# Gate-up product in bf16 parts, one head at a time, in the transposes' bank

**Profiler page.** The page is one execution under the profiler, slowest core; times in us unless marked ns, Lnnn a source line. Parts: engine busy times, 40 slices in busy tenths (PEclk is TensorE's granted clock), DMA queues, the critical chain, the costliest instruction groups (busy, mean ns, idle before and its releaser), DMA issues.

```text
span 763.2 us, 16402 instructions; the slowest of 8 cores (760.3 to 763.2 us)
## 1 busy us (share of the span) xinstructions
PE 700.3 (92%) x6336; PEld 550.3 (72%) x6336; DVE 425.0 (56%) x666; ACT 275.4 (36%) x419; POOL 187.7 (25%) x152
## 2 busy tenths in 40 slices
PE   1638699999999999999999999999999999999993
PEld 0527588888888888868878759687587776886961
DVE  5446567676767676636443555255544545544454
ACT  3123344444444443345232532315423254232321
POOL 3033102021303030311051322413315033160420
PEclk9959999999999999999999999999999999999998
DMA  9999623349623233399982013130030210301112
GB/s 203 201 221 215 144 81 101 90 101 188 141 91 96 69 97 96 88 185 180 175 163 53 15 56 99 43 118 20 30 125 15 84 42 15 125 15 58 69 70 109
DMA packets 33102, 77.94 MB, mean 102 GB/s; under 512 B 4593, under 2 KB 7153, under 8 KB 33026
## 3 DMA queue, kind: packets, MB, share of 16 engines
q1 hardware_dynamic: 22050, 55.37, 24.4%
q0 software_dynamic: 10976, 21.53, 18.7%
HBM read 71.41 MB, written 17.56 MB: 117 GB/s over the span
## 4 chain that ended last, share of the span: by engine, by line
PE 83%; DMA 5%; DVE 4%; issue 4%; ACT 3%; SPq 1%; POOL 0%; DVEq 0%; POOLq 0%; ACTq 0%
PE bigB L264 29%; PE bigA L264 27%; PE bigA L274 7%; PE bigB L274 6%; PE ps L315 2%; DMA ws<-w_units 2%; PE pk L327 2%; DMA r<-r 1%; PE tp L338 1%; PE bigA L380 1%; DMA ro<-ro 1%; DVE r L635 1%; PE ps L469 1%; PE tp L492 1%; PE ps L471 1%
## 5 line engine op out<-in xcount | busy, mean ns | idle before, releaser
L264 PE MATMUL bigB<-hR,ws 128*128 128x256 bf16 x1600 | 186.2, 276 | 0.0
L264 PE MATMUL bigA<-hR,ws 128*128 128x256 bf16 x1472 | 171.1, 275 | 6.1 <-DMA ws<-w_units 4.4
L264 PEld LDWEIGHTS bigB<-hR,ws 128*128 128x128 bf16 x1600 | 156.2, 99 | 22.9 <-issue 3.6
L264 PEld LDWEIGHTS bigA<-hR,ws 128*128 128x128 bf16 x1472 | 143.5, 99 | 27.0 <-issue 8.6
L1058 ACT ACTIVATE ra<-ps 128x1024 bf16<-128x1024 f32 x60 | 61.3, 1021 | 82.0 <-PE ps L315 82.0
L1287 POOL TENSOR_TENSOR ra<-r 128x1024 bf16<-128x1024 f32 x16 | 37.6, 2348 | 152.4 <-DMA r<-r 141.1
L264 PE MATMUL bigB<-GR,ws 128*128 128x256 bf16 x544 | 63.8, 277 | 1.4 <-DVE GR L812 1.0
L264 PEld LDWEIGHTS bigB<-GR,ws 128*128 128x128 bf16 x544 | 53.6, 99 | 10.3 <-issue 3.5
L715 DVE TENSOR_TENSOR ra<-ra,maskF 128x1024 bf16<-128x1024 bf16 x60 | 54.0, 900 | 11.9 <-ACT ra L1058 11.8
L264 PE MATMUL bigA<-GR,ws 128*128 128x256 bf16 x480 | 54.9, 273 | 1.3 <-DVE GR L823 0.8
L264 PEld LDWEIGHTS bigA<-GR,ws 128*128 128x128 bf16 x480 | 46.4, 98 | 8.1 <-issue 2.8
(11 more groups left out here) (165 smaller groups left out, 1030.9 us busy)
## 6 DMA issues: line engine op xcount, KB each, us to landing
ws<-w_units POOLq DMA_DIRECT2D x18, 1024.0 KB, 16.4
x<-x SPq DMA_DIRECT2D x27, 512.0 KB, 4.1
r<-r SPq DMA_DIRECT2D x64, 128.0 KB, 2.3
out<-x SPq DMA_DIRECT2D x15, 512.0 KB, 3.2
hscr<-hR SPq DMA_DIRECT2D x8, 512.0 KB, 3.8
yscr<-ys SPq DMA_DIRECT2D x16, 256.0 KB, 3.2
hR<-hscr SPq DMA_DIRECT2D x8, 512.0 KB, 4.4
ys<-yscr SPq DMA_DIRECT2D x16, 256.0 KB, 2.6
```

The source lines that it names most:

```text
L264: m = e.matmul(p[:, c * 256:(c + 1) * 256], lhsT=w[:, k, c * 128:(c + 1) * 128], rhs=src[:, k, :], start=(k == 0), stop=(k == 7))
```

**Old kernel.**

- time, median of 3 runs: 765.95 us (765.53 to 766.55)
- the profiled execution's own time: 764.77 us
- its span, slowest core: 763.2 us
- TensorE matmul busy: 700.3 us (92%)
- VectorE busy: 425.0 us (56%)
- ScalarE busy: 275.4 us (36%)
- GpSimd busy: 187.7 us (25%)
- share of the chain that ended last: TensorE, DMA, VectorE: 83%, 5%, 4%
- granted TensorE clock, mean of each core: 0.975 to 0.981

**Task.**

```python
gk = jnp.einsum('btr,re->bte', b_low, b_gate_up[layer]) + b_gate_bias[layer]   # rank 16 -> 4 heads x 128
log_a = jax.nn.log_sigmoid(gk.astype(jnp.float32)) / GATE_TAU
o_b = gated_linear_attention(b_q..., b_k..., b_v..., log_a...)
# there: b = cumsum(log_a) in a chunk; q_e = q * exp(b); k_e = k * exp(-b); att = causal(q_e k_e^T);
#        o = att v + q_e state; state is decayed and gains k^T v
```

**Modification.** The float32 gate-up product of two heads becomes a bf16 product of one head. The projection's weights are repeated six times and the gate's weights six times (the bias three times), and VectorE turns the copies into bf16 parts (leading, middle and last) on 99 rows, so that one product sums the six pairs of parts. It is written to `tp`, not to the large banks. The projections `LOW` of the second pass move to the end of the group before. The keys of both blocks of a group are transposed together and copied by one ScalarE instruction. The scans, `ln` and the exponentials move within their engines' programs.

```diff
@@ -52,12 +52,8 @@
             o += [("Q", 2), ("KV", 1), ("GA", 0), ("Q", 3), ("MA", 0), ("GA", 1), ("MA", 1)]
             continue
         o.append(("GA", 2 * g))
-        if last:
-            o.append(("GK", 0))
         if g:
             o.append(("YA", 2 * g - 2))
-        if last:
-            o.append(("GK", 1))
...
     for g in range(NG):
-        logs = g % 2 == 1 and g < NG - 1
         o.append(("YB", 2 * g - 2) if g else ("YA", 2 * NG - 2))
-        if logs:
-            o.append(("LOW", (g + 1) // 2))
         o.append(("GB", 2 * g))
-        if logs:
-            o.append(("GK", g + 1))
         o.append(("GB", 2 * g + 1))
-        if logs:
-            o.append(("GK", g + 2))
         o.append(("YB", 2 * g - 1) if g else ("YA", 2 * NG - 1))
         o += [("MB", 2 * g), ("MB", 2 * g + 1)]
         if g < NG - 1:
             o += [("V", 2 * g + 2), ("V", 2 * g + 3)]
         if g:
             o += [("OUT", 2 * g - 2), ("OUT", 2 * g - 1)]
+        if g % 2 == 0 and g < NG - 2:
+            o.append(("LOW", g // 2 + 1))
         if g < NG - 1:
             o += [("QE", g + 1), ("KE", g + 1)]
...
-        blT = sb("blT", [32, 512], F32)
+        lowf = sb("lowf", [96, 512], F32)
+        lowm = sb("lowm", [128, 512], BF16)
+        lows = sb("lows", [128, 512], BF16)
+        gups = sb("gups", [128, 512], BF16)
...
             def claim_tp(freed_by, count):
 
-                if tp_freed[0] is not None and tp_freed[0] != ("v_oT", tp_freed[0][1]) or freed_by == "a_kT":
+                if tp_freed[0] is not None and tp_freed[0] != ("v_oT", tp_freed[0][1]) or freed_by in ("a_kT", "a_gk"):
                     e.wait_ge(s[tp_freed[0][0]], tp_freed[0][1])
                 tp_freed[0] = (freed_by, count)
...
-                        m = e.matmul(bank(u)[0:16, t * 256:(t + 1) * 256], lhsT=wlow[:, k, :], rhs=hr(2 * lb + t, True)[:, k, :],
+                        m = e.matmul(bank(u)[0:96, t * 256:(t + 1) * 256], lhsT=wlow[:, k, :], rhs=hr(2 * lb + t, True)[:, k, :],
                                      start=(k == 0), stop=(k == 7))
                 m.then_inc(s["p_LOW"], 1)
...
-            def GK(i):
-                u = ("GK", i)
-                if i % 2 == 0:
-                    e.wait_ge(s["v_low"], i // 2 + 1)
-                claim(u)
-                for hh in range(2):
-                    h = 2 * (i % 2) + hh
-                    m = e.matmul(bank(u)[:, hh * 512:(hh + 1) * 512], lhsT=gup_sb[0:17, h * 128:(h + 1) * 128], rhs=blT[0:17, :],
-                                 start=True, stop=True)
-                m.then_inc(s["p_GK"], 1)
+            def GK(lb, h):
+
+                i = 4 * lb + h
+                if h == 0:
+                    e.wait_ge(s["v_low"], lb + 1)
+                claim_tp("a_gk", i + 1)
+                e.matmul(tpf[:], lhsT=gups[0:99, h * 128:(h + 1) * 128], rhs=lows[0:99, :], start=True, stop=True
+                         ).then_inc(s["p_GK"], 1)
...
-            def kT(n):
-                claim_tp("a_kT", n + 1)
-                for h in range(4):
-                    m = e.transpose(out=tp8[:, h, :], in_=KE[:, h, tok(n % 2)], identity=ident[:])
+            def kT(g):
+                claim_tp("a_kT", g + 1)
+                for b in range(2):
+                    for h in range(4):
+                        m = e.transpose(out=tp8[:, 4 * b + h, :], in_=KE[:, h, tok(b)], identity=ident[:])
                 m.then_inc(s["p_kT"], 1)
...
                         if last:
-                            GK(1)
+                            GK(0, 0)
...
                             GA(0)
+                        if last:
+                            GK(0, 1)
...
                         if last:
                             V(0)
+                            GK(0, 2)
...
+                        if last:
+                            GK(0, 3)
...
-                if logs:
-                    LOW((g + 1) // 2)
+                lb = (g + 1) // 2
                 att(n0)
-                kT(n0)
+                kT(g)
                 GB(2 * g)
                 o(n0)
                 inc(n0, 0)
                 if logs:
-                    GK(g + 1)
+                    GK(lb, 0)
                 GB(2 * g + 1)
                 inc(n0, 1)
                 if logs:
-                    GK(g + 2)
+                    GK(lb, 1)
                 if g:
                     YB(2 * g - 1)
                 else:
                     YA(2 * NG - 1)
                 att(n1)
-                kT(n1)
+                if logs:
+                    GK(lb, 2)
                 MB(2 * g)
                 o(n1)
                 inc(n1, 0)
+                if logs:
+                    GK(lb, 3)
                 MB(2 * g + 1)
                 inc(n1, 1)
                 obT(n0)
@@ -610,6 +610,8 @@
                 obT(n1)
                 if g:
                     OUT(n0 - 1)
+                if g % 2 == 0 and g < NG - 2:
+                    LOW(g // 2 + 1)
                 if nxt:
                     QEp(g + 1)
                     KEp(g + 1)
...
             def low(lb):
                 e.wait_ge(s["p_LOW"], lb + 1)
                 if lb > 0:
-                    e.wait_ge(s["p_GK"], 2 * lb)
-                e.tensor_copy(out=blT[0:16, :], in_=bank(("LOW", lb))[0:16, 0:512]).then_inc(s["v_low"], 1)
+                    e.wait_ge(s["p_GK"], 4 * lb)
+                x_ = bank(("LOW", lb))[0:96, 0:512]
+                e.tensor_copy(out=lows[0:96, :], in_=x_).then_inc(s["v_spl"], 1)
+                e.wait_ge(s["v_spl"], 3 * lb + 4)
+                e.scalar_tensor_tensor(out=lowf[:], in0=lows[0:96, :], scalar=part_low[0:96, 0:1], in1=x_, op0=ALU.mult, op1=ALU.add
+                                       ).then_inc(s["v_spl"], 1)
+                e.wait_ge(s["v_spl"], 3 * lb + 5)
+                e.tensor_copy(out=lowm[0:96, :], in_=lowf[:]).then_inc(s["v_spl"], 1)
+                e.wait_ge(s["v_spl"], 3 * lb + 6)
+                e.scalar_tensor_tensor(out=lows[0:96, :], in0=lowm[0:96, :], scalar=part_low[0:96, 1:2], in1=lowf[:],
+                                       op0=ALU.mult, op1=ALU.add).then_inc(s["v_low"], 1)
+
+            def gup_parts():
+
+                e.wait_ge(s["dgup"], 16)
+                e.tensor_copy(out=gups[0:99, :], in_=gup_sb[:]).then_inc(s["v_spl"], 1)
+                e.wait_ge(s["v_spl"], 1)
+                e.scalar_tensor_tensor(out=gup_sb[:], in0=gups[0:99, :], scalar=part_gup[0:99, 0:1], in1=gup_sb[:],
+                                       op0=ALU.mult, op1=ALU.add).then_inc(s["v_spl"], 1)
+                e.wait_ge(s["v_spl"], 2)
+                e.tensor_copy(out=lowm[0:99, :], in_=gup_sb[:]).then_inc(s["v_spl"], 1)
+                e.wait_ge(s["v_spl"], 3)
+                e.scalar_tensor_tensor(out=gups[0:99, :], in0=lowm[0:99, :], scalar=part_gup[0:99, 1:2], in1=gup_sb[:],
+                                       op0=ALU.mult, op1=ALU.add).then_inc(s["v_gup"], 1)
...
-                    e.wait_ge(s["p_kT"], 2 * g)
+                    e.wait_ge(s["p_att"], 2 * g)
+                    e.wait_ge(s["p_kT"], g)
...
@@ -968,8 +990,15 @@
                         h(2 * g + 4)
                     elif sl == 6 and 2 * g + 5 < NBLK:
                         var(2 * g + 5)
-                    elif last and sl in (4, 5, 6):
-                        scan(0, sl - 4)
+                    elif last and sl == 0:
+                        low(0)
+                    elif last and sl == 7:
+                        scan(0, 3)
+                    if last and sl == 6:
+                        scan(0, 0)
+                        scan(0, 1)
+                    if g == 4 and sl == 3:
+                        gup_parts()
...
-                if logs:
-                    low(lb)
...
-                if logs:
-                    scan(lb, 0)
-                    scan(lb, 1)
                 inc(n1, 0)
                 var_o(n1)
-                if logs:
-                    scan(lb, 2)
-                    scan(lb, 3)
                 inc(n1, 1)
                 ob(n1)
                 obT(n0)
+                if logs:
+                    for hh in range(4):
+                        scan(lb, hh)
                 if g:
                     c_add(n0 - 2)
                     c_var(n0 - 2)
                 obT(n1)
                 if g:
                     c_add(n0 - 1)
+                if g % 2 == 0 and g < NG - 2:
+                    low(g // 2 + 1)
+                if g:
                     c_fin(n0 - 2)
                     c_var(n0 - 1)
...
-            def kT(n):
-                e.wait_ge(s["p_kT"], n + 1)
-                if n >= 2:
-                    e.wait_ge(s["p_inc"], 2 * (n - 1))
-                e.activation(out=KTOK[n % 2], in_=tp8[:, 0:4, :], func=AF.Copy).then_inc(s["a_kT"], 1)
+            def kT(g):
+                e.wait_ge(s["p_kT"], g + 1)
+                if g > 0:
+                    e.wait_ge(s["p_inc"], 4 * g)
```

(101 more changed lines are left out.)

**Predicted.** TensorE, 92% busy and nearly gapless from slice 8 to 38, was taken as the bound. It gains 15.3 + 1.5 - 4.8 = 12.0 us, 1 us comes back: 766.0 - 11.0 = 755.0 us, range 751.5 to 758.5 us.

**Effect.** Run time went down by 1.2%.

The changed kernel took 754.8 to 757.9 us (median 756.2 us of three compared runs) against 765.5 to 766.6 us. The ratio is 0.9875, with a 95% interval of 0.9853 to 0.9897: 9.6 us less. A fourth run of 829.8 us, in which the granted TensorE clock of cores 0 to 3 was only 0.86 to 0.89, is left out, as are all runs disturbed in this way.

A forecast was written before the change was run, and what follows sets the result against it.

The forecast's parts named there:

- TensorE bounds the kernel there: Slice 8 to slice 38: TensorE is nearly gapless, 92% busy over the span; time spared moves the end unless waits replace it.
- The float32 products hold 15.3 us: Gate-up product on TensorE: one pair of heads holds it for 1.91 us, eight pairs 15.3 us in all.
- 0.3 us for one bf16 product: Gate-up product in bf16: 0.22 us each in a batch, estimated 0.3 us alone with bank change and wait, 4.8 us for sixteen.
- Waits of 0.5 us in three groups go: Product after a group's second pair waits 0.52 us for VectorE over the big banks; counted 0.5 us in three groups, 1.5 us.
- 1 us for all that comes back: Allowance of 1 us for transposes' waits for exponentials, later scans, and added VectorE steps.
- the transposes' waits: Last group of the first half: heads share the attention transposes' bank, so some transposes wait for a ScalarE exponential; within 1 us.
- the VectorE steps fall mostly in idle time: Three more steps per low-rank result and four in the first half for splitting weights fall mostly in idle time; within 1 us.
- The scans: Last group of the first half: scans, 1.6 us each, end later, close to when second-half queries and keys need them.
- the rival: Each of sixteen products waits about 0.75 us for the exponential, 12 us in all; time stays about 767 us; chance of same 0.03.

**Why the prediction came out right, and where its sum was off.**

The forecast was 755.0 us, from 766.0 us less 11.0; measured was a ratio of 0.9875 (0.9853 to 0.9897), 9.6 us less, with a median of 756.2 us and runs from 754.8 to 757.9 us.

**The main cause.** A float32 product of two heads, 512 columns each, held TensorE for 2.00 us in a stretch where TensorE hardly ever waits. The bf16 product of one head on 99 rows holds it for 0.22 us. Eight pairs became sixteen products: 12.5 us less. This gain is kept only together with the moves, above all because the product left the two large PSUM banks. With the bf16 parts alone, the product still taking turns in the large banks, the kernel took 764.2 us (ratio 0.9984): TensorE then waited 0.8 and 2.0 us in each group with a gate-up product for ScalarE (1.02 us) and VectorE (1.22 us) to read the bank that it needed next, which the long float32 product had covered, and once on each core the granted clock fell to 0.50 behind such a wait, which cost 1.67 us. With the moves alone and float32 operands the kernel took 766.6 us (ratio 1.0007). Added up from TensorE's timelines from the first low-rank projection on, the bf16 parts alone are worth 1.1 us (2.7 us without the fall of the clock), the moves alone cost 1.6 us, and the two together bring 9.9 us.

The Trainium skill, "FP8 and Floating Point Precision", section "TensorE Precision Notes", says that true FP32 takes four passes through the array. The trace agrees in cost: 1.91 us for two heads are 4.3 times the 0.44 us of two in bf16, though it shows two records to a head and not four. "Perfetto Trace Analysis" of the Trainium skill, section "Optimizing Tensor Performance", advises to rotate independent products through different PSUM banks so that reading one out overlaps the next; the 2.0 us wait here shows that a product of 0.44 us in the rotation leaves too little to overlap with.

**Step by step.**

- TensorE bounds the kernel there, so what it is spared moves the end: right. In every run the kernel's time followed what TensorE's timeline gained or lost, to within 1.4 us.
- The float32 products hold 15.3 us: a little low. The prediction counted 1.91 us for a pair and left out 0.09 us that pass before it starts; it was 16.0 us.
- 0.3 us for one bf16 product, an estimate: too high; it was 0.22 us, even alone between other products, and 3.5 us instead of 4.8 us for the sixteen.
- Waits of 0.5 us in three groups go: right, 1.5 us.
- 1 us for all that comes back: this is the term that was mis-sized. It was about 4.8 us. Two attention transposes waited 0.33 and 1.02 us for the exponential, the second because it stood behind another ScalarE instruction of 1.02 us; a dense product waited 0.84 us for the projection's bank, which the program hands back only after the fourth VectorE step, though the last two no longer read it (they ended 1.4 us after the second, so handing it back there might save this wait; not run); two waited 0.64 and 0.98 us for the scaled queries behind those steps; groups without a gate-up product grew by 0.1 to 0.2 us, 0.5 us in all; and a first-pass product waited 0.52 us for VectorE, which had been busy without a gap since it began to split the weights; this wait stands on all cores of every kernel that splits them and on none of the others.
- The prediction named the transposes' waits and said that the VectorE steps fall mostly in idle time. The second failed. VectorE is only 57% busy, but the steps run where a result is due: with one step instead of four, which leaves out the middle and last parts, TensorE's timeline was 2.85 us shorter and the kernel took 753.1 us; with the projections of the second pass put back behind the first product of their own group it was 2.15 us shorter and the kernel took 753.7 us. The scans, which it expected to end close to the first queries, brought no wait.

With the measured terms the sum is 12.5 + 1.5 - 4.8 = 9.2 us, close to the 9.6 us measured. Three terms missed, two in the kernel's favour (0.7 and 1.3 us) and one against it (3.8 us), and partly cancelled: that the forecast came within 1.4 us is in part luck.

**What failed in the rival.** A wait of 0.75 us at each of the sixteen products for the exponential that frees the transposes' bank, which would have kept the time at 767 us, did not come: none of the products waited, and behind only two of the sixteen did the next transposes wait, both in the first pass, since in the second 3.5 us of dense products lie between one use of the transposes' bank and the next.

**What stays open.** The keys' transposes for two blocks at once were not undone by themselves; that they cause the 0.1 to 0.2 us in groups without a gate-up product is likely (all four kernels with these transposes show it, also the one with the projections put back, and the one with the bf16 parts alone does not), but not shown. Nor does a run tell whether the bank alone, without this and the other moves, would have kept the gain; the waits point to the bank, and putting the projections back lost none of it. In the profile of the kernel before, two of the eight cores, the slowest among them, had a stretch at half clock that cost 1.7 us, and in that of the changed kernel none had one there; how much of the 9.6 us this makes is not known. Stages before the first projection differ by some microseconds between cores of one run, in both kernels, and, but for the 0.52 us wait named above, no effect of the split or of the larger weight loads can be read there.

**What to carry to other kernels.**

Where an engine has no gaps, shortening an instruction gains its time only if what it had been covering is covered by something else: count, for each buffer in a rotation, the work that lies between its writing and its next use, with the shortened instruction in it. Put new steps for an idle engine where nothing due stands behind them in its program; its share of busy time doesn't tell. Two parts of a change of which one alone brought 1.2 us and the other nothing were worth 9.6 us together, so test parts apart and together before dropping one.

**What the runs showed of the hardware beyond what was expected.**

A float32 product among bf16 ones costs time to get into: 0.09 us before a pair of heads (1.91 us), and in the kernel with one float32 head at a time 1.14 us for one, of which 1.05 us lie between its start and the next product's. A bf16 product of 99 rows and 512 columns costs 0.22 us even when it stands alone between products of other shapes and writes another bank. The Trainium skill, "TensorE: Matmul & The Clock Gate", section "Step-by-step: what each phase is for", gives a back-to-back gap of about 216 ns for 512 columns; here the distance was the same for a product standing alone.

A wait of TensorE may cost more than its own length; that it does is likely, but not shown. In the kernel with the bf16 parts in the large banks, the granted clock of every core fell once from 1.00 to 0.50 (2.4 to 1.2 GHz) just after TensorE had gone on from a 2.0 us wait, and the dense product there took 5.32 us instead of 3.65. Two of the three such waits on each core were followed by no fall.
